# A two-block decoder on one core: the last expert's tail, zero products ahead of two waits, and an earlier memory load

## The chip, the core and the metric

The kernel runs on one core of a Trainium2 chip. TensorE (PE in the rows) multiplies and writes into PSUM; VectorE (DVE), ScalarE (ACT) and GpSimd (POOL) compute beside it, SyncE (SP) issues most of the DMA transfers. Each engine works through its own queue in order, and the engines meet at semaphores. The metric is the time of one execution in microseconds. TensorE's clock has two levels, 1.2 and 2.4 GHz; the profile gives the granted share of the full clock.

## The reference

Two blocks, one behind the other, on 256 tokens of 1024 channels in f32. The first has two layers: attention (sliding window and stick-breaking) in layer 0 and a gated linear recurrence (HGRN) in layer 1, each followed by cross attention to a memory of 256 rows and by a feed-forward block with a short convolution. The second has a pooling mixer with a feed-forward block, then sparse attention with a mixture of eight experts. What the change touches, cut down:

```python
for l in range(DEPTH):                                     # first block
    x = x + mixer_l(rms_norm(x, norm_mix[l]))              # l = 1: hgrn2_mixer, ends in "@ w_out"
    mem_n = rms_norm(mem, norm_mem[l])                     # the memory, normalised for this layer
    x = x + memory_cross_attention(rms_norm(x, norm_cross[l]), mem_n, ...)
    x = x + conv_ffn(rms_norm(x, norm_ffn[l]), ...)
h = pool_mixer(x, pool_w, pool_scale)                      # second block: window means minus x, @ w_grp
x = layer_norm(ALPHA * x + h); x = layer_norm(ALPHA * x + swiglu(x))
x = layer_norm(ALPHA * x + nsa_mixer(x))
for e in range(N_EXPERTS):                                 # two experts for each token
    y = y + combine[:, e:e + 1] * swiglu(xt, w_gu[e], w_down[e])
x = layer_norm(ALPHA * x + y)
```

## The kernel before

Channels lie on the 128 partitions, tokens on the free axis, so the activations `x` are 8 blocks of 128x256. All weights come as one stream of 1 MB **slots** (128x2048), which SyncE loads into six `raw` buffers, each as soon as the slot that had it is used. f32 products are made of three products of rounded operands: ScalarE rounds a slot to its high half (`split_hi`, L561, into one of four `whi` buffers), VectorE subtracts it for the low half (`split_lo`, L1807, `wlo`, in place of the raw slot), and TensorE forms high x high, high x low and low x high (L1019 to L1021; for the experts L1648 to L1650). Activations are halved in the same way into `hh` (high) and `hl` (low). The order on each engine is written out by hand; ScalarE rounds four slots ahead of TensorE (`DEPTH`), and behind each slot stands what belongs to the stage. `slot_used` counts the slots that TensorE is through with.

**Zero products.** `keep_warm(bank, n)` (L1026) issues n products of a zero matrix, 256 columns each, into a PSUM bank that nobody reads; they stand ahead of a wait of TensorE.

**The memory load.** The rows of the memory are loaded once for each layer into the work blocks W(24) to W(31) (L689, on ScalarE's queue). In layer 1 these blocks hold the recurrence's output gate before. ScalarE ends the recurrence with `out_squares`, `out_log`, `out_rstd` and `out_round`, four quarters each; the last act as the high halves for `hg_out`, a projection of four slots. Behind them it loads the constants of the pool stage, waits until all four quarters of `hg_out`'s input are there (`h_ready`), loads the memory, waits for it, and squares it (L694); VectorE folds the squares (L1864), and TensorE sums them over the partitions (`folded_norm_pe`, L1105) behind the second slot of `hg_out`. VectorE then normalises the memory and halves it (L2087, L2089) for the slots of keys, which follow `hg_out`.

**The pool stage.** Behind the feed-forward of layer 1 TensorE has no weights' work until VectorE has formed the window sums and the first quarter's halves (L2416 to L2432, L1902). Ahead of that wait stand 24 and 20 zero products (L1458, L1465). Then come 4 x 12 products of the mixer, and the column sums of the layer norm (L1099).

**The tail of the experts.** The few-token branch is the one that runs. For each expert TensorE forms the gate and up products, the down products, and spreads the output back to the tokens (`few_spread`, L1694 and L1695). The output is kept in two halves, the high one by ScalarE (`few_keep_y`, L959) once all slots of the expert are used, the low one by VectorE (L2655), and the spreading waits for it (`y_kept`). As the roundings run four slots ahead, the last expert's down loop rounds four slots of zeros that the stream ends with, its padding, and which no product reads.

## Time and profile before

| | |
|---|---|
| median of 3 runs | 2410.12 us (2408.43 to 2411.41) |
| the profiled execution's own time | 2409.01 us |
| its span, first to last instruction | 2407.10 us |
| TensorE busy | 2329.9 us, 97% of the span |
| VectorE, ScalarE busy | 1894.5 us (79%), 1346.4 us (56%) |
| mean granted clock of TensorE | 0.991 |
| recurrence's end and `hg_out` | about 600 to 638 us of the span |
| pool stage | about 950 to 984 us |
| behind the last expert's products | 2379.7 us to the end |

The profile is of one execution, and times in rows count from its span's start. Busy time says how much an engine worked, not whether others waited; that is read from the waits and the timelines.

### The profile page before, as it was taken

To read this page: it belongs to the slowest core of one execution; us is meant where nothing else is said; L and a number is where in the kernel's file an instruction comes from. 1 tells how busy PE (TensorE), PEld (TensorE's weight loads), DVE (VectorE), ACT (ScalarE), POOL (GpSimd) and SP (SyncE) were. 2 spreads that over 40 slices of the span, in tenths; PEclk is the share of its full clock that TensorE was granted. 3 is DMA by queue.
4 is the path that set the end of the run, shared out by engine and by line. 5 is a ranking of instruction groups with operands and counts; after the bars stand their busy time and mean duration, and the time that the engine had idled before them with its cause. 6 is when DMAs were issued, how large, how long until landed. Compare 5 with 4: busy or idle time off the path is not lost.

```text
span 2407.1 us, 37033 instructions
## 1 busy us (share of the span) xinstructions
PE 2329.9 (97%) x15383; PEld 2112.7 (88%) x15383; DVE 1894.5 (79%) x2094; ACT 1346.4 (56%) x1320; POOL 2.4 (0%) x8
## 2 busy tenths in 40 slices
PE   9899999999999999999998899999999999999997
PEld 9699999999999999999997778888888888888886
DVE  6786896887877969554567579988998989898897
ACT  5555333454453334433426357776777677777775
POOL 0000000000000000000000000000000000000000
PEclk9999999999999999999999999999999999999999
DMA  6143454542434454455331259999999999999995
GB/s 254 53 174 124 143 187 179 184 141 106 149 141 140 177 187 162 170 177 191 136 115 40 71 218 374 374 360 344 359 376 358 346 358 376 357 343 358 374 360 218
DMA packets 163415, 556.85 MB, mean 231 GB/s; under 512 B 8752, under 2 KB 8880, under 8 KB 124976
## 3 DMA queue, kind: packets, MB, share of 16 engines
q1 hardware_dynamic: 162048, 547.45, 62.2%
q10 hardware_dynamic: 1008, 6.49, 0.7%
q8 instruction: 125, 2.05, 0.3%
q0 software_dynamic: 192, 0.52, 0.1%
q14 instruction: 42, 0.34, 0.1%
HBM read 552.86 MB, written 1.05 MB: 230 GB/s over the span
## 4 chain that ended last, share of the span: by engine, by line
PE 70%; DVE 3%; ACT 3%; issue 1%; DMA 1%; DVEq 0%; ACTq 0%; SPq 0%
PE ps L1648 12%; PE ps L1650 12%; PE ps L1649 12%; PE ps L1019 8%; PE ps L1021 8%; PE ps L1020 8%; PE ps L1156 2%; ACT whi L561 1%; PE ps L1099 1%; PE ps L1414 1%; PE ps L1627 1%; DMA raw<-stream 1%; DVE wlo L1807 0%; PE ps L1694 0%; DVE x L2668 0%
## 5 line engine op out<-in xcount | busy, mean ns | idle before, releaser
L1807 DVE TENSOR_TENSOR wlo<-raw,whi 128x2048 fp32r<-128x2048 f32 x519 | 1186.9, 2289 | 256.1 <-ACT whi L561 195.5
L561 ACT ACTIVATE whi<-raw 128x2048 fp32r<-128x2048 f32 x519 | 993.7, 1916 | 573.3 <-PE ps L1021 350.0
L1019 PE MATMUL ps<-hh,whi 128*128 128x256 f32 x2080 | 596.6, 287 | 11.5 <-DVE hl L1902 7.1
L1020 PE MATMUL ps<-hl,whi 128*128 128x256 f32 x2080 | 591.1, 284 | 0.0
L1021 PE MATMUL ps<-hh,wlo 128*128 128x256 f32 x2080 | 590.9, 284 | 0.0
L1019 PEld LDWEIGHTS ps<-hh,whi 128*128 128x128 f32 x2080 | 401.9, 193 | 14.5 <-DVE hl L1902 7.2
L1020 PEld LDWEIGHTS ps<-hl,whi 128*128 128x128 f32 x2080 | 402.0, 193 | 0.4
L1021 PEld LDWEIGHTS ps<-hh,wlo 128*128 128x128 f32 x2080 | 401.7, 193 | 0.0
L1648 PE MATMUL ps<-whi,hh 128*128 128x512 f32 x896 | 358.2, 400 | 2.0 <-DVE hl L2619 2.0
L1650 PE MATMUL ps<-wlo,hh 128*128 128x512 f32 x896 | 350.8, 392 | 0.0
L1649 PE MATMUL ps<-whi,hl 128*128 128x512 f32 x896 | 349.6, 390 | 0.0
L1020 PE MATMUL ps<-alo,whi 128*128 128x256 f32 x720 | 203.7, 283 | 0.0
L1650 PEld LDWEIGHTS ps<-wlo,hh 128*128 128x128 f32 x896 | 168.6, 188 | 37.0
L1648 PEld LDWEIGHTS ps<-whi,hh 128*128 128x128 f32 x896 | 168.6, 188 | 34.7 <-DVE hl L2619 2.2
L1649 PEld LDWEIGHTS ps<-whi,hl 128*128 128x128 f32 x896 | 169.0, 189 | 33.2
L1648 PE MATMUL ps<-whi,ahi 128*128 128x512 f32 x448 | 177.7, 397 | 0.0
L1650 PE MATMUL ps<-wlo,ahi 128*128 128x512 f32 x448 | 175.3, 391 | 0.0
L1649 PE MATMUL ps<-whi,alo 128*128 128x512 f32 x448 | 174.7, 390 | 0.0
L1019 PE MATMUL ps<-ahi,whi 128*128 128x256 f32 x528 | 149.4, 283 | 0.0
L1021 PE MATMUL ps<-ahi,wlo 128*128 128x256 f32 x528 | 149.4, 283 | 0.0
L1020 PEld LDWEIGHTS ps<-alo,whi 128*128 128x128 f32 x720 | 138.1, 192 | 0.3
L671 ACT ACTIVATE work<-work 128x256 f32<-128x256 f32 x44 | 18.5, 420 | 175.7 <-DVE work L2038 175.7
(359 smaller groups left out, 2668.9 us busy)
## 6 DMA issues: line engine op xcount, KB each, us to landing
raw<-stream SPq DMA_DIRECT2D x519, 1024.0 KB, 5.5
work<-w_in ACTq DMA_DIRECT2D x1, 2240.0 KB, 8.7
stage<-stage_consts ACTq DMA_DIRECT2D x4, 512.0 KB, 4.1
work<-mem_in ACTq DMA_DIRECT2D x2, 1024.0 KB, 5.8
x<-x_in SPq DMA_DIRECT2D x1, 1024.0 KB, 4.9
out<-x SPq DMA_DIRECT2D x4, 256.0 KB, 2.3
const<-consts SPq DMA_DIRECT2D x1, 548.5 KB, 9.4
work<-work POOLq DMA_DIRECT2D x4, 128.0 KB, 2.7
```

The costliest lines, as they stand in the source:

```text
L561: nc.scalar.activation(whi[hi_at(g, odd)][:, :], raw[g % RAWS][:, :], ACT.Copy).then_inc(hi_ready, 1)
L1019: mm(out_ap, hi_w, hi_x, start=start, stop=False, **kw)
L1020: mm(out_ap, hi_w, lo_x, start=False, stop=False, **kw)
L1021: return mm(out_ap, lo_w, hi_x, start=False, stop=stop, **kw)
L1099: last = mm(ps[:, bank, 0:BLK], C("ones"), src[:, b * BLK:(b + 1) * BLK], start=(b == 0), stop=(b == NB - 1))
L1156: return nc.tensor.transpose(dst, src, ident)
L1414: last = mm(ps[:, 4 + col // 4, (col % 4) * P:(col % 4 + 1) * P], keys[:, ks * P:(ks + 1) * P], queries[:, qs * P:(qs + 1) * P], start=Tru ...
L1627: last = mm(to, tokens[:, tt * 1024 + n * P:tt * 1024 + (n + 1) * P], takes[:, tt], start=part == 0 and tt == 0, stop=part == 1 and tt == 1)
L1648: mm(out_ap, hi_x, hi_w, start=start, stop=False, **kw)
L1649: mm(out_ap, lo_x, hi_w, start=False, stop=False, **kw)
L1650: return mm(out_ap, hi_x, lo_w, start=False, stop=stop, **kw)
L1807: V.tensor_tensor(wlo[g % RAWS][:, :], raw[g % RAWS][:, :], whi[hi_at(g, odd)][:, :].bitcast(F32), ALU.subtract).then_inc(lo_ready[g % RAW ...
```

## The change

Four edits. The load of the memory becomes a function of its own; layer 0 calls it where it stood, layer 1 behind `out_round(1)`, without the wait for `h_ready`. `past_last` leaves out the four roundings of the padding on ScalarE and on VectorE; SyncE still loads the padding. The zero products ahead of pool become 58 + 20, and 40 new ones stand ahead of the wait for the last output.

```diff
+        def past_last(e, part, s):
+            return e == EXPERTS - 1 and part == 1 and s + DEPTH >= PHASES["moe_down1"].n
...
+            def load_memory():
+                act.dma_start(W(24, 8), mem_in).then_inc(mem_loaded, 16)
...
             def xa_act(layer, before):
                 u0, kv = XA_U[layer], PHASES[f"kv{layer}"]
-                act.wait_ge(h_ready, QUARTERS * (2 + 6 * layer))
-                act.dma_start(W(24, 8), mem_in).then_inc(mem_loaded, 16)
+                if layer == 0:
+                    act.wait_ge(h_ready, QUARTERS * 2)
+                    load_memory()
...
             out_log(3)
             out_round(1)
+            load_memory()
             out_rstd(3)
             out_round(2)
             out_round(3)
...
                         if s == 1:
                             few_keep_hi(e, q)
-                        split_hi(down.g + s + DEPTH, e, e % 2)
+                        if not past_last(e, part, s):
+                            split_hi(down.g + s + DEPTH, e, e % 2)
...
             ffn_pe(1, 12, norm=7, idle=18)
-            keep_warm(7, 24)
+            keep_warm(7, 58)
...
                 for e in range(EXPERTS):
                     few_expert(e)
+                keep_warm(7, 40)
                 pe.wait_ge(y_kept, EXPERTS)
...
-                            split_lo(down.g + s + DEPTH, e, e % 2)
+                            if not past_last(e, part, s):
+                                split_lo(down.g + s + DEPTH, e, e % 2)
```

ScalarE at the end of the recurrence, before: `work` holds the normalised output and the memory, `hh` its high half, `hf` squares; behind a row stands what it waits for.

```order
L583 ACTIVATE hh<-work 128x512 [waits norm_scaled]
L874 ACTIVATE work<-work 128x512 [waits hg_ln]
L870 ACTIVATE work<-ps,const 128x512 [waits hg_osum]
L583 ACTIVATE hh<-work 128x512 [waits norm_scaled]
L874 ACTIVATE work<-work 128x512 [waits hg_ln]
L583 ACTIVATE hh<-work 128x512 [waits norm_scaled] x2
L896 DMA stage<-stage_consts 128x1024
L689 DMA work<-mem_in 128x2048 [waits h_ready]
L694 ACTIVATE hf<-work 128x512 [waits mem_loaded]
```

The same place now (lines are those of the changed kernel):

```order
L587 ACTIVATE hh<-work 128x512 [waits norm_scaled]
L883 ACTIVATE work<-work 128x512 [waits hg_ln]
L879 ACTIVATE work<-ps,const 128x512 [waits hg_osum]
L587 ACTIVATE hh<-work 128x512 [waits norm_scaled]
L691 DMA work<-mem_in 128x2048
L883 ACTIVATE work<-work 128x512 [waits hg_ln]
L587 ACTIVATE hh<-work 128x512 [waits norm_scaled] x2
L906 DMA stage<-stage_consts 128x1024
L703 ACTIVATE hf<-work 128x512 [waits mem_loaded]
```

The load has moved ahead of one exponential, two roundings and the load of the constants, and has lost its wait; the squaring still waits for it.

ScalarE at the end of the last expert, before: `whi` are the high halves of slots, `ahi` that of the activations, `few_r` that of the output.

```order
L953 ACTIVATE ahi<-ps 128x256 [waits few_turned]
L561 ACTIVATE whi_62<-raw_52 128x2048 [waits slot_used,raw_loaded3]
L561 ACTIVATE whi_63<-raw_53 128x2048 [waits slot_used,raw_loaded4]
L561 ACTIVATE whi_64<-raw_54 128x2048 [waits slot_used,raw_loaded5]
L561 ACTIVATE whi_61<-raw_49 128x2048 [waits slot_used,raw_loaded0]
L561 ACTIVATE whi_62<-raw_50 128x2048 [waits slot_used,raw_loaded1]
L561 ACTIVATE whi_63<-raw_51 128x2048 [waits slot_used,raw_loaded2]
L959 ACTIVATE few_r<-ps,small 128x1024 [waits spread_out,slot_used]
```

And now:

```order
L987 ACTIVATE work<-ps 128x256 [waits few_tok,slot_used]
L963 ACTIVATE ahi<-ps 128x256 [waits few_turned]
L565 ACTIVATE whi_64<-raw_50 128x2048 [waits slot_used,raw_loaded1]
L565 ACTIVATE whi_61<-raw_51 128x2048 [waits slot_used,raw_loaded2]
L963 ACTIVATE ahi<-ps 128x256 [waits few_turned]
L565 ACTIVATE whi_62<-raw_52 128x2048 [waits slot_used,raw_loaded3]
L565 ACTIVATE whi_63<-raw_53 128x2048 [waits slot_used,raw_loaded4]
L969 ACTIVATE few_r<-ps,small 128x1024 [waits spread_out,slot_used]
```

The last four roundings are gone, and the high half of the output follows the last slot that is used; VectorE's queue has lost its four subtractions in the same way.

TensorE at the same place now, where `few_r` are the output's halves and the spreading matrix; before, the row of zeros was not there:

```order
L1659 MATMUL ps<-whi_63,ahi 128x512
L1660 MATMUL ps<-whi_63,alo 128x512
L1661 MATMUL ps<-wlo_59,ahi 128x512
L1037 MATMUL ps<-zero 128x256 x40
L1705 MATMUL ps<-few_r 128x256
L1706 MATMUL ps<-few_r 128x256
```

The 40 zero products stand between the last product of the experts and the first of the last spreading.

## Rows read from the trace of the kernel before

**Rows 1.** TensorE's waits: engine, line, releaser: us in total, times, longest.
```profile
PE ps L1019 <- DVE hl L1902: 7.1, 4, 4.2
PE ps L1694 <- DVE few_r L2655: 5.7, 1, 5.7
PE ps L1105 <- DVE hf L1864: 3.3, 1, 3.3
```

**Rows 2.** Busy time by stretch, all engines; PEclk is the granted clock.
```profile
626.00:628.00 2.00, 2.00 (x11) 2.00 (x10) 2.00 (x3) 0.89 (x2) 0.00 (x0) 0.50 0.00 0
...
2386.00:2388.00 2.00, 2.00 (x11) 2.00 (x11) 0.45 (x1) 0.00 (x0) 0.00 (x0) 0.50 0.03 8
```

**Rows 3.** Timeline of ScalarE at the memory load: start, duration, line [idle before].
```profile
609.85 0.64 ACT L583 ACTIVATE hh<-work 128x512 fp32r<-128x512 f32 x1
...
611.86 0.34 ACTq L896 DMA_DIRECT2D stage<-stage_consts  x1
613.24 0.34 ACTq L689 DMA_DIRECT2D work<-mem_in  x1
620.14 2.19 ACT L694 ACTIVATE hf<-work 128x512 f32<-128x512 f32 x4 [7.66 <-DMA work<-mem_in]
```

**Rows 4.** Timeline of TensorE around the sum behind the second slot.
```profile
621.33 0.28 PE L1021 MATMUL ps<-hh,wlo 128*128 128x256 f32 x1
624.90 1.22 PE L1105 MATMUL ps<-hf,const 128*128 128x256 f32 x2 [3.30 <-DVE hf L1864]
...
626.13 0.41 PE L1020 MATMUL ps<-hl,whi 128*128 128x256 f32 x1
...
628.40 0.28 PE L1019 MATMUL ps<-hh,whi 128*128 128x256 f32 x1
...
638.47 0.28 PE L1019 MATMUL ps<-alo,whi 128*128 128x256 f32 x1
```

**Rows 5.** The two memory loads: ns of issue, and us to landing (min, median, max).
```profile
L689 ACTq DMA_DIRECT2D work<-mem_in x2: 334/334/335, 123.6 to 613.2; - x2
...
DMA to landing us min/median/max: 4.8/5.8/6.9
```

**Rows 6.** Timeline of VectorE: the memory's squares folded, the last low half.
```profile
622.37 2.48 DVE L1864 TENSOR_TENSOR hf<-hf 128x512 f32<-128x512 f32 x4 [5.79 <-ACT hf L694]
...
636.68 0.69 DVE L2089 TENSOR_TENSOR ahi<-work,alo 128x512 fp32r<-128x512 f32 x1
```

**Rows 7.** Timeline of TensorE at the pool stage.
```profile
950.79 5.44 PE L1026 MATMUL ps<-zero 128*128 128x256 f32 x44
960.44 0.58 PE L1019 MATMUL ps<-hh,whi 128*128 128x256 f32 x1 [4.21 <-DVE hl L1902]
...
968.82 3.62 PE L1099 MATMUL ps<-x,const 128*128 128x256 f32 x16
```

**Rows 8.** Timeline of VectorE at the pool stage: last low quarter, slot rounding.
```profile
963.06 0.69 DVE L1902 TENSOR_TENSOR hl<-hf,hh 128x512 fp32r<-128x512 f32 x1 [0.16 <-ACT hh L583]
...
969.99 2.29 DVE L1807 TENSOR_TENSOR wlo<-raw,whi 128x2048 fp32r<-128x2048 f32 x1
```

**Rows 9.** Stretches at the kernel's start, zero products alone (PE, weight loads, DVE).
```profile
4.00:8.00 4.00, 4.00 (x24) 4.00 (x24) 0.00 (x0) 1.00 1.02 422
8.00:12.00 4.00, 4.00 (x36) 4.00 (x35) 0.00 (x0) 1.00 1.00 416
```

**Rows 10.** Timeline of ScalarE behind the last expert.
```profile
2381.69 1.10 ACT L959 ACTIVATE few_r<-ps,small 128x1024 fp32r<-128x1024 f32 x1
```

**Rows 11.** Timeline of VectorE behind the last expert.
```profile
2384.03 1.28 DVE L2655 SCALAR_TENSOR_TENSOR few_r<-ps,small,few_r 128x1024 fp32r<-128x1024 f32 x1
```

**Rows 12.** Timeline of TensorE from the last product to the sums.
```profile
2379.27 0.39 PE L1650 MATMUL ps<-wlo,ahi 128*128 128x512 f32 x1
2385.36 0.58 PE L1694 MATMUL ps<-few_r 128*128 128x256 f32 x1 [5.70 <-DVE few_r L2655]
...
2390.24 3.62 PE L1099 MATMUL ps<-x,const 128*128 128x256 f32 x16
```

## The prediction

> **What bounds the kernel now.** The page comes first: TensorE is busy nearly throughout, so time can only be won where it stands still, or where it runs at the lower of its two clocks (1.2 GHz instead of 2.4). The list of TensorE's waits names three places that the change touches [rows 1]: 5.7 us before the last spreading, 4.2 us (the longest of four) before the mixer's products of the pool stage, and 3.3 us before the sum of squares behind the second slot of `hg_out`. Behind such gaps the granted clock is 0.50 [rows 2]. For each place I then read the timeline of TensorE and of the engines that it waits for; the reader is to see in them who is late, and how far apart products start.
>
> **The memory load.** ScalarE issues the load at 613.24, behind that of the stage's constants at 611.86; it lands 6.88 us later, at 620.14. The four squarings then take 2.19 us [rows 3], VectorE's folding 2.48 us [rows 6], and the sum starts at 624.90, 4.76 us behind the landing. TensorE was through with its second slot at 621.33 + 0.12 = 621.45 [rows 4].
>
> In the change the load stands right behind the rounding that begins at 609.85 and lasts 0.64 us, ahead of the constants, and without a wait of its own; I put its issue at 609.9 to 610.5, the start and the end of that rounding. Its landing comes 4.8 to 6.9 us after, the two that the trace shows for this load [rows 5], at 614.7 to 617.4, and the sum may start at 619.4 to 622.1: before TensorE is free, or at worst 0.65 us after. I take the former, since the 1 MB loads of the weights, which share the DMA engines, start again only when the first slot frees a buffer, at 621.45 - 48 x 0.12 = 615.7. So the gap goes, and the lower clock with it. The price is read from TensorE's rows: the second product behind the sum starts at 626.13, the thirteenth at 628.40, and between them the clock comes back. Sum and first product took 1.23 us (624.90 to 626.13) at the lower clock and take half of that, 0.61, at the full one; eleven products more at 0.12 us are 1.32 us. The thirteenth then starts at 621.45 + 0.61 + 1.32 = 623.38: 628.40 - 623.38 = **5.02 us** [rows 4].
>
> Does something else hold then? VectorE does not win all of it: its rounding after next waits for a ScalarE rounding that itself waits for the end of the second slot. I put its gain at 4 us. TensorE asks next for the memory's low halves; their last quarter was ready at 636.68 + 0.69 = 637.37 [rows 6], and the slot that begins with them started at 638.47 [rows 4]. Moved by 4 and by 5 us that is 633.4 and 633.4, and the slot comes to the last quarter only after three others of 12 x 0.12 = 1.44 us each. So 4.3 us are left.
>
> Behind the load stand two roundings and the last exponential ahead of them. The issue itself takes 0.33 us of ScalarE's queue [rows 5], and the activation ahead of it runs 0.64 us, so I take it as hidden; if the queue stood still for it, the last quarters of `hg_out`'s input would come up to 0.33 us later. The Trainium skill (Advanced Engine Details and Errata, Sequencer Loop) says that further engine instructions can be read and queued while the sequencer works on a control instruction. By that rule the term is 5.0 us, by the full row it would be 4.7; no row of before has a load between two activations of which the second is ready, to show which. The bounds of the term are 4.0 (a late landing and the 0.33 us together) and 5.1 us.
>
> **The zero products ahead of pool.** Today 44 of them run from 950.79 for 5.44 us; TensorE then waits 4.21 us for the first low quarter and starts the mixer's 48 products at 960.44, 26 of them at the lower clock; the sums behind them start at 968.82 [rows 7]. Of 0.12 us each, (5.44 - 0.28) / 43, the 78 end at 950.79 + 78 x 0.12 = 960.15, 0.3 us before the quarter is ready, and hold nothing up. The 48 products then take 48 x 0.12 = 5.76 us and 0.1 us for the first: the sums start at 966.30 and not at 968.82, **2.52 us** earlier. The quarters are there: the last one ends at 963.06 + 0.69 = 963.75 [rows 8] and is asked for at 960.5 + 3 x 1.44 = 964.9. VectorE's additions follow in the same order as before, and its slot rounding between them and the norm (2.29 us from 969.99 [rows 8]) would end at about 969.7, just ahead of the sums' end at 966.3 + 3.6 = 969.9. The bounds are 2.0 (that rounding or a quarter 0.5 us late) and 2.6 us.
>
> Do zero products keep the clock up? At the start of the kernel TensorE has nothing else: 24 of them fall into 4 to 8 us, 36 into the next 4 us [rows 9]. So the clock even rises on them alone.
>
> **The tail.** The last product of the experts starts at 2379.27 and ends 0.39 us later [rows 12]. ScalarE still rounds padding slots, each behind its load, and keeps the high half of the last output only at 2381.69, for 1.10 us [rows 10]; VectorE keeps the low half at 2384.03, for 1.28 us [rows 11]; the spreading starts at 2385.36, after a gap of 5.70 us [rows 12]. Four roundings on each of the two engines go; the padding's loads stay, and run beside. ScalarE and VectorE are then idle when the last product ends: the high half is kept from 2379.7 to 2380.8, the low half from 2380.9 to 2382.2. That alone would bring the spreading 3.2 us forward. But the 40 zero products stand ahead of the wait. They start 0.23 us after the last product, at 2379.50, and end 40 x 0.12 = 4.80 us later, at 2384.30: they cover the wait and outlast it by 2.1 us. The spreading starts 1.06 us earlier than before. Behind it stood, up to the end of the sums, 2390.24 + 3.62 - 2385.36 = 8.50 us [rows 12], of which the spreading at the lower clock [rows 2]. At the full clock it is 16 x 0.12 = 1.92 for the spreading, 8 x 0.12 = 0.96 for the zero products behind it and 3.62 for the sums, 6.50: 2.00 less. VectorE's additions do not hold the sums, since its first pair is done 1.3 us after half the spreading, before the sums ask. Sum of the tail: 1.06 + 2.00 = **3.06 us**, with bounds of 2.0 (half a microsecond worse at two places) and 4.0.
>
> **The sum.** 5.02 + 2.52 + 3.06 = 10.6 us, by the bounds 8.0 to 11.7. The profiled execution took 2409.01 us, 1.91 us of it around its span of 2407.10; it would become 2398.4. It lies 1.1 us below the median of the three runs (2410.12) and inside them (2408.43 to 2411.41). Against the mean of all four, 2409.7, the sum gives 2399.1; I say **2399**. A difference under 0.2% (4.8 us) is about what a measurement of this kernel cannot tell from none.
>
> **The rivals.**
> - The memory load is not what ends the wait: it lands as late as before because it meets the weights' loads, or another input of the next slots is late by as much. For it: 6.9 us for the one load against 4.8 for the other [rows 5]. Against it: the load's queue has nothing else before the constants. Then 10.6 - 5.0 = 5.6 us remain, 2404.
> - The zero products give nothing: what they gain in clock the low quarters, the additions or their own number take back. For it: the 0.3 and the 0.2 us that are left at pool are thin. Then 5.0 us of the load and 1.1 us of the tail remain, 6.1, or 2403.6.
> - Slower: a stretch of zero products alone falls to the lower clock, 0.213 us each. The 78 then end at 950.79 + 16.6 = 967.4, 7.0 us after the quarter is ready, the 40 at 2388.0, 2.7 us after the old start, and what follows is as slow as before. Less the 5.0 us of the load, that is 4.7 us slower, 2414. It decides from a pitch of 0.21 us on, where 118 products of 0.09 us more have eaten the 10.6. For it: 24 in the 4 us of the first row are 0.167 us each. Against it: the 36 right behind at 0.111 [rows 9], and the 44 in 5.44 us at the very place [rows 7].
>
> **Chances.** The forecast has 0.78 (its own range, the bounds of the sum against the mean and 1.5 us of spread, is 2396.5 to 2403); the load without gain 0.08, the zero products without gain 0.06, slower 0.04; 0.04 is left for what I do not see. The first three end faster, but the two rivals by only 5.6 and 6.1 us, so that the spread decides, and I count half of them as no change. Faster by over 0.2%: 0.87; within 0.2%: 0.09; slower: 0.04. The range, 2396 to 2404, takes in both rivals at its upper end.
>
> **What the profile after would show.** Right: the load issued near 610 and landed before 617.5, and no wait of TensorE before the sum behind the second slot; no gap before the mixer's products and a granted clock of 1.00 through to the sums; the spreading 5.0 us behind the start of the last product (now 6.1), at a pitch of 0.12 us, and no rounding on ScalarE or VectorE behind the last real slot. Wrong: a gap left at one of the three places, a clock of 0.50 inside or behind the zero products, or a spreading more than 5.5 us behind the last product.

## The result and the profile after

The changed kernel takes 2403.54 us (median of 10 runs, 2400.44 to 2407.57), the kernel before beside it 2412.12 us (10 runs, 2408.43 to 2414.39). The ratio is 0.9967, with a 95% interval of 0.9957 to 0.9977: faster by 0.33%, some 8 us. The forecast was 10.6 us and 2399. The profiled execution took 2400.90 us, its span is 2398.9 us (before 2407.1); the two profiled executions differ by 8.11 us. The ten runs of the kernel before lie 2.4 us above the 2409.7 from which the forecast counted, so of the 4.5 us between 2399 and 2403.54 some 2.1 belong to the change.

Laid beside each other product by product, the two traces show where TensorE's lead grows. How much earlier the same product starts in the kernel after: 0.12 us in `hg_out` ahead of the sum, 5.20 behind it, 7.71 behind the mixer's products, 7.51 at the experts' last product, 8.57 at the first product of the last spreading, 9.00 at the sums behind it, and 8.12 at the end of the span.

**The memory load.** ScalarE's timeline of the kernel after at the recurrence's end (start, duration, engine and line; a `q` behind the engine means its queue; in brackets the idle time before and what ended it):

```profile
608.64 0.63 ACT L883 ACTIVATE work<-work 128x512 f32<-128x512 f32 x1
608.69 0.34 ACTq L691 DMA_DIRECT2D work<-mem_in  x1
609.16 0.69 ACT L879 ACTIVATE work<-ps,const 128x512 f32<-128x512 f32 x1
609.73 0.64 ACT L587 ACTIVATE hh<-work 128x512 fp32r<-128x512 f32 x1
610.26 0.63 ACT L883 ACTIVATE work<-work 128x512 f32<-128x512 f32 x1
...
613.40 2.19 ACT L703 ACTIVATE hf<-work 128x512 f32<-128x512 f32 x4 [1.03 <-DMA work<-mem_in]
```

The load is issued at 608.69 instead of 613.24 [rows 3], ahead of the two activations that stand before it in the queue (609.16, and the rounding at 609.73). Both of these start as far behind the one at 608.64 as without the load. The squares start 4.71 us behind the issue. TensorE at the second slot's end:

```profile
621.21 0.28 PE L1032 MATMUL ps<-hh,wlo 128*128 128x256 f32 x1
621.33 0.60 PE L1116 MATMUL ps<-hf,const 128*128 128x256 f32 x2
621.57 0.47 PE L1030 MATMUL ps<-hh,whi 128*128 128x256 f32 x1
```

The sum follows the slot without a gap, where 3.3 us of standing still and a clock of 0.50 stood before [rows 2, 4].

**The pool stage.** TensorE's zero products ahead of the mixer's products, the first of these, and the first of the sums behind them:

```profile
945.61 9.52 PE L1037 MATMUL ps<-zero 128*128 128x256 f32 x78
...
955.25 0.39 PE L1030 MATMUL ps<-hh,whi 128*128 128x256 f32 x1
955.48 0.28 PE L1031 MATMUL ps<-hl,whi 128*128 128x256 f32 x1
...
961.11 1.24 PE L1110 MATMUL ps<-x,const 128*128 128x256 f32 x5
```

From the first zero product to the sums it is 961.11 - 945.61 = 15.50 us; before it was 968.82 - 950.79 = 18.03 [rows 7].

**The tail.** TensorE's timeline behind the experts' last product:

```profile
2371.77 0.39 PE L1661 MATMUL ps<-wlo,ahi 128*128 128x512 f32 x1
2371.99 4.96 PE L1037 MATMUL ps<-zero 128*128 128x256 f32 x40
2376.79 0.28 PE L1705 MATMUL ps<-few_r 128*128 128x256 f32 x1
...
2378.58 0.28 PE L1706 MATMUL ps<-few_r 128*128 128x256 f32 x1
2380.18 1.22 PE L1037 MATMUL ps<-zero 128*128 128x256 f32 x8 [1.31 <-issue]
2381.23 3.62 PE L1110 MATMUL ps<-x,const 128*128 128x256 f32 x16
```

The spreading starts 5.02 us behind the start of the last product (before 6.09 [rows 12]) and runs at 0.12 us each. Then stands a gap of 1.31 us that was not there before. It is put down to "issue", which means that the engine waited for nothing that the profile shows as a releaser. The waits of TensorE in this stretch name it in the same way:

```profile
PEld ps L1037 <- issue: 1.5, 1, 1.5
PE ps L1037 <- issue: 1.3, 1, 1.3
```

What TensorE's queue does there is found under the line of the branch `with pe.If(few_flag(pe))`: the jump past the other branch, that for many tokens. The record of that line, of the kernel before and of the one after (its executions, min, median and max of their durations in ns, first and last start in us). Before:

```profile
L1734 PEldq COMPARE_BRANCH  x2: 92/1750/3407, 1390.1 to 2385.4; - x2
```

And after:

```profile
L1745 PEldq COMPARE_BRANCH  x2: 92/1822/3553, 1382.7 to 2376.6; - x2
```

The first execution, into the branch, takes 0.09 us. The second, at its end, takes 3.4 us before and 3.55 us after. It starts within 0.2 us of the spreading. The spreading has 16 products, and in all the profiles below 15 to 17 products still have to start when the jump begins. Before, at 0.21 us each, the spreading lasted 3.4 us and hid the jump; now it lasts 1.9 us and does not.

**The end of the output.** SyncE stores the output in four transfers. Their time from issue to landing, before:

```profile
DMA to landing us min/median/max: 2.2/2.3/2.3
```

And after:

```profile
DMA to landing us min/median/max: 2.2/2.3/3.1
```

The last one lands 0.9 us later (3.15 us behind its issue instead of 2.27). In its time the DMA queues show one packet of 8 KB for an instruction queue, which the kernel before does not have there (stretch from 2394 us to the end):

```profile
q1 hardware_dynamic: 550, 1.00, 53.8%
q14 instruction: 1, 0.01, 0.4%
```

### The profile page after: what moved, and what is told of

Same layout as the page of the kernel before. It is cut to its first block, busy times and chain, and to the rows that moved or that the text cites. A ratio compares the mean times of both kernels' runs of the same rounds, so it can differ in the third digit from the quotient of the medians.

```text
span 2398.9 us, 37169 instructions
## 1 busy us (share of the span) xinstructions
PE 2333.6 (97%) x15457; PEld 2116.2 (88%) x15457; DVE 1885.4 (79%) x2090; ACT 1338.0 (56%) x1316; POOL 2.4 (0%) x8
## 4 chain that ended last, share of the span: by engine, by line
PE 71%; DVE 3%; ACT 3%; issue 1%; DVEq 0%; ACTq 0%
PE ps L1659 12%; PE ps L1661 12%; PE ps L1660 12%; PE ps L1030 9%; PE ps L1032 8%; PE ps L1031 8%; PE ps L1167 2%; ACT whi L565 1%; PE ps L1110 1%; PE ps L1425 1%; PE ps L1638 1%; PE ps L1037 1%; PE ps L1705 0%; DVE wlo L1819 0%; DVE small L1975 0%
## 5 line engine op out<-in xcount | busy, mean ns | idle before, releaser
L1030 PEld LDWEIGHTS ps<-hh,whi 128*128 128x128 f32 x2080 | 400.2, 192 | 10.6 <-issue 5.7
```

What stands on the lines that cost most here:

```text
L1030: mm(out_ap, hi_w, hi_x, start=start, stop=False, **kw)
```

## The experiments

Single edits at the tail move 2400 us by a thousandth, and elsewhere in the kernel the clock differs from run to run. So the runs are compared in their traces from the start of the experts' last product on; the timed ratios stand beside that. The table is worked out from the timelines; starts and the end are us behind the start of that product, "jump lasts" and "store to end" (from the last store's issue to the end of the span) are durations in us.

| kernel | spreading starts | jump lasts | sums start | store to end | end of span | ratio to before (95%) |
|---|---|---|---|---|---|---|
| before | 6.09 | 3.41 | 10.96 | 2.67 | 27.80 | |
| after | 5.02 | 3.55 | 9.47 | 3.56 | 27.18 | 0.9967 (0.9957 to 0.9977) |
| z40_alone | 5.98 | 3.74 | 10.91 | 2.66 | 27.74 | 1.0005 (0.9995 to 1.0014) |
| pad_alone | 2.91 | 3.77 | 7.86 | 3.56 | 25.58 | 0.9993 (0.9982 to 1.0003) |
| zeros20 | 2.91 | 3.65 | 7.75 | 3.56 | 25.47 | 0.9971 (0.9960 to 0.9982) |
| zeros0 | 2.91 | 3.84 | 7.94 | 3.54 | 27.32 | 0.9967 (0.9955 to 0.9979) |
| no_else20 | 2.91 | none | 5.87 | 3.90 | 23.93 | one run |
| own_if | 11.40 | 5.65 | 14.25 | 3.53 | 31.95 | 0.9993 (0.9980 to 1.0005) |
| own_if20 | 8.49 | 6.24 | 11.73 | 3.56 | 29.45 | 0.9985 (0.9976 to 0.9994) |
| early_nopad | 3.03 | 3.72 | 7.50 | 3.58 | 25.23 | 0.9958 (0.9941 to 0.9974) |
| in16 | 3.33 | 3.35 | 6.29 | 3.54 | 23.99 | 0.9961 (0.9947 to 0.9975) |
| zeros20_shift | 2.91 | 3.43 | 7.52 | 2.67 | 24.35 | one run |
| zeros20_shift_timed | 2.91 | 3.59 | 7.68 | 2.67 | 24.50 | 0.9944 (0.9931 to 0.9957) |
| in16_shift | 3.75 | 3.77 | 6.70 | 2.66 | 23.52 | 0.9951 (0.9938 to 0.9963) |
| in16_13_shift | 5.23 | 3.73 | 8.09 | 2.68 | 24.93 | 0.9960 (0.9948 to 0.9972) |
| mem_alone | 6.14 | 3.37 | 11.10 | 2.67 | 27.94 | 0.9988 (0.9976 to 0.9999) |
| pool_alone | 5.97 | 3.31 | 11.17 | 2.67 | 28.00 | 0.9993 (0.9979 to 1.0007) |

The theory: the gap is the rest of the jump, so what the full clock saves in the spreading is not passed on. The rivals: the delay belongs to a fixed time or to the padding's loads; or the clock counts after all and the gap has another cause.

### Fewer zero products at the tail

```diff
-                keep_warm(7, 40)
+                keep_warm(7, 20)
```

> The changed kernel with 20 zero products instead of 40 ahead of the wait for the last output. Theory (the jump): in the changed kernel TensorE's jump over the other branch begins with the first product of the last spreading and lasts 3.5 us, so 1.3 us of the gap behind the spreading is the rest of the jump. The 20 zero products end at about 2374.4, the output is kept at 2374.6, so the spreading and the jump start 1.9 to 2.0 us earlier (5.0 becomes 3.0 us behind the start of the last product), the gap of 1.3 to 1.5 us behind the spreading stays, and the profiled span falls from 2398.9 to 2397.0. Rival (the delay belongs to something at a fixed time, such as the padding's loads on the DMA engines): the spreading starts earlier, the zero products behind it do not, the gap grows to 3.3 us and the span stays at 2398.9.

Measured: the spreading starts at 2.91, the jump with it, a gap stays behind the spreading, and the sums start 1.72 us earlier than in the changed kernel. The gap moved with the spreading, so it does not belong to a fixed time. The span itself is 2400.7 us where 2397.0 was expected, as TensorE reaches the last product 3.4 us later, by a lower clock in stretches that the edit does not touch.

```diff
-                keep_warm(7, 40)
```

> The changed kernel with no zero products ahead of the wait for the last output. Theory (the jump): TensorE stands still for 2.7 us and then spreads at the lower clock, at 0.21 us each, but the 3.4 us of the spreading lie under the jump of 3.5 us, so the sums behind start only 0.2 to 0.4 us later than with 20 zero products: span 2397.3, faster than the changed kernel by 1.6 us. Rival (the clock counts, as the prediction had it): 2.0 us later than with 20 zero products, as slow as the changed kernel, span 2398.9 or more.

The sums start at 7.94, 0.2 us later than with 20 zero products. But the ground given for it was wrong in this run: the spreading ran at the full clock here, after 2.5 us of standing still, and the clock fell only later, in the sums. The stretches of this run by busy time (columns: length, then busy us and instructions of PE, PEld, DVE, ACT and POOL, then the granted clock, the share of the DMA engines, and GB/s):

```profile
2376.00:2378.20 2.20, 2.10 (x16) 1.96 (x16) 0.83 (x3) 1.28 (x1) 0.00 (x0) 1.00 0.05 11
2378.20:2381.00 2.80, 0.99 (x8) 0.93 (x8) 1.70 (x3) 0.00 (x0) 0.00 (x0) 1.00 0.03 9
2381.00:2384.00 3.00, 3.00 (x10) 2.46 (x9) 0.00 (x0) 0.00 (x0) 0.00 (x0) 0.52 0.01 3
```

The end is 1.85 us later than with 20 zero products, all but 0.2 of it behind the start of the sums. Where the lower clock falls decides what it costs: in the sums it moved the end, in the spreading, under the jump, it cost the sums nothing, as the run without the padding alone shows below.

### The spreading behind the jump

```diff
-                keep_warm(7, 40)
-                pe.wait_ge(y_kept, EXPERTS)
-                few_spread(EXPERTS - 1, 0, 5)
-                few_spread(EXPERTS - 1, 1, 3)
             with pe.Else():
...
+            keep_warm(7, 40)
+            with pe.If(few_flag(pe)):
+                pe.wait_ge(y_kept, EXPERTS)
+                few_spread(EXPERTS - 1, 0, 5)
+                few_spread(EXPERTS - 1, 1, 3)
             keep_warm(7, 8)
```

> The changed kernel with the wait for the last output and the last spreading taken out of the few-token branch, behind the other branch and the 40 zero products, in a branch of their own that has no other side. The work is the same. Theory (the jump): TensorE's long jump now begins some 16 products ahead of the end of the experts' products, lies under them and the 40 zero products, and the zero products and sums follow the spreading without the gap of 1.3 us: span 2397.5, 1.4 us less than the changed kernel. Rival (the gap has another cause): the gap stays and the span stays at 2398.9.

> As the kernel with the spreading in a branch of its own, with 20 zero products instead of 40. Theory (the jump): both gains add, 1.9 us from the earlier start and 1.4 us from the gap: span 2395.5. If the jump is then no longer covered (20 zero products are 2.4 us, the products ahead of them 3.6 us, against a jump of 3.5 us) a gap of up to 1 us stands ahead of the spreading. Rival (another cause): no faster than with 20 zero products alone, 2397.0 by the theory of the jump, 2398.9 by that of a fixed time.

Both missed: the spans are 2403.9 and 2406.2 us. The gap behind the spreading is gone, as the theory had it, but the jump became longer and lay ahead of the zero products. TensorE in the run with 40:

```profile
2371.93 0.39 PE L1661 MATMUL ps<-wlo,ahi 128*128 128x512 f32 x1
2373.81 0.97 PE L1037 MATMUL ps<-zero 128*128 128x256 f32 x6 [1.48 <-issue]
2376.82 6.68 PE L1037 MATMUL ps<-zero 128*128 128x256 f32 x34 [2.04 <-issue]
```

The jump began 3.8 us ahead of the last product's start and took 5.65 us (6.24 in the other run). Its fetch of 16 KB of code started 3.3 us behind the jump's start (3.7 in the other run), where it is 1.2 us in the changed kernel. In these 4 us the loads of the padding keep the DMA engines busy (columns as above, their share is the last but one; in the other run it is 0.95 and 0.79):

```profile
2368.00:2370.00 2.00, 2.00 (x11) 1.65 (x10) 0.00 (x0) 0.00 (x0) 0.00 (x0) 1.00 0.85 315
2370.00:2372.00 2.00, 2.00 (x11) 1.59 (x9) 0.00 (x0) 0.00 (x0) 0.00 (x0) 1.00 0.62 254
```

A second fetch, six zero products behind the jump's target, cost another 2.04 us, and then the clock fell, so that 34 zero products took 6.68 us. The suspicion is that the padding's loads hold up the fetch of the jump; `early_nopad` below tests it.

### Each part of the tail alone, and the two other edits alone

```diff
+                keep_warm(7, 40)
                 pe.wait_ge(y_kept, EXPERTS)
```

> The kernel before with one edit: 40 zero products ahead of the wait for the last output. The padding is still rounded, so the output is kept as late as before, 6.0 us behind the start of the last product, and the zero products (4.8 us) cover most of the wait. By the prediction's step (what stands behind the spreading at the full clock takes 6.5 instead of 8.5 us) the sums start 2.0 us earlier, span 2405.1. By the theory of the jump (3.5 us from the start of the spreading, whatever its pitch) the spreading takes 0.12 us each instead of 0.21, a gap of 1.3 to 1.5 us opens behind it, and the sums start 0.2 to 0.4 us earlier, span 2406.8.

This run isolates the step of the forecast. Its trace is within 0.3 us of that of the kernel before up to the experts' last product. The spreading starts 0.11 us earlier, at the full clock, and the whole gain is eaten:

```profile
2379.34 4.95 PE L1026 MATMUL ps<-zero 128*128 128x256 f32 x40
2388.97 1.22 PE L1026 MATMUL ps<-zero 128*128 128x256 f32 x8 [1.71 <-issue]
```

The sums start at 10.91 instead of 10.96, and the timed ratio is 1.0005. The 2.0 us of the forecast are not there.

```diff
-                        split_hi(down.g + s + DEPTH, e, e % 2)
+                        if not past_last(e, part, s):
+                            split_hi(down.g + s + DEPTH, e, e % 2)
```

(and the same for `split_lo`)

> The kernel before with one edit: the padding is not rounded, no zero products at the tail. By the theory of the jump the spreading starts 2.9 instead of 6.1 us behind the last product, and the sums 3.0 us earlier (as in the run with no zero products: at the full clock for the spreading, at the lower one for a part of the sums, 1.6 us). If fewer instructions on VectorE and ScalarE are what brings an instruction fetch into the last transfer of the output, that transfer ends 3.55 us behind its issue instead of 2.67, 0.9 us later: together the span falls by 0.5 us, to 2406.6. If the late end was chance, it stays at 2.67 and the span falls by 1.4 us, to 2405.7.

The sums start 3.10 us earlier and the span's end comes 2.22 us earlier behind the last product, the other 0.88 being the store's. The lower clock fell into the spreading here, whose last product starts 3.07 us behind its first, under a jump of 3.77, and cost nothing at the sums (columns as above):

```profile
2386.00:2389.00 3.00, 3.00 (x16) 3.00 (x15) 1.29 (x2) 1.21 (x1) 0.00 (x0) 0.53 0.04 8
```

The span is 2408.5 us all the same, as this run reached the last product 3.6 us later than the kernel before, by stretches that lie ahead of everything that the edit takes away.

```diff
             out_round(1)
+            load_memory()
             out_rstd(3)
```

(and the old load and its wait left out in layer 1, as in the whole change)

> The kernel before with one edit: the second layer's load of the memory put ahead of the two roundings. By the prediction the term is 5.0 us, span 2402.1, with no wait before the sum behind the second slot. Rival: a later wait takes a part back and the gain is under 4 us, span above 2403.1. The output's last transfer: 2.67 us from issue to end if the fetch comes from the padding's edit, as no instruction of VectorE is gone here.

```diff
-            keep_warm(7, 24)
+            keep_warm(7, 58)
```

> The kernel before with one edit: 58 instead of 24 zero products ahead of pool's wait. By the prediction 2.5 us from the full clock, span 2404.6. Rival: the longer stretch of zero products ends behind the quarter or later work holds, gain under 1 us, span above 2406.1. The output's last transfer as in the kernel before, 2.67 us from issue to end.

Product by product against the kernel before, the load alone brings TensorE 5.09 us forward between the second slot and the next (from 1.25 us behind to 3.84 ahead), and the zero products alone 2.53 us between the zero products and the sums (from 0.40 to 2.93). In the changed kernel the two are 5.08 and 2.52. The spans are 2408.3 and 2406.2 us, where 2402.1 and 2404.6 were expected. In both runs the last store is as quick as before (2.67 us to the end), so the late store comes with the padding's edit.

The timed ratio of the load alone is 0.9988 (0.9976 to 0.9999), 2.9 us where the trace shows 5.09 at the place; that of the zero products alone is 0.9993 (0.9979 to 1.0007), 1.7 us and not told from none. The profiled run of the load alone lost 5.9 us again between 985 and 1346 us, by the clock. The stretches 1150 to 1260 and 1260 to 1420 us in the kernel before (columns as above):

```profile
1150.00:1260.00 110.00, 106.51 (x858) 103.76 (x857) 66.16 (x84) 39.96 (x39) 1.16 (x2) 0.98 0.36 127
1260.00:1420.00 160.00, 141.24 (x1100) 119.10 (x1099) 102.51 (x245) 75.69 (x182) 1.03 (x2) 0.96 0.20 69
```

And in this run:

```profile
1150.00:1260.00 110.00, 106.67 (x829) 103.98 (x829) 64.03 (x84) 37.09 (x37) 1.17 (x2) 0.94 0.34 118
1260.00:1420.00 160.00, 140.88 (x1083) 118.24 (x1083) 99.66 (x241) 74.42 (x181) 1.03 (x2) 0.94 0.20 67
```

These stages have many short waits of TensorE, and which of them end in the lower clock differs from run to run. Whether an edit that moves them in time shifts that on the average was not settled.

The sizes at the two places also depend on the profile that stands for the kernel before. In the four profiles with the old zero products ahead of pool, the time from the first of them to the sums is 18.03, 17.95, 16.97 and 16.98 us (before, `z40_alone`, `pad_alone`, `mem_alone`); in the thirteen with the edit it is 15.5. In `pad_alone` it is 966.80 - 949.82:

```profile
949.82 5.44 PE L1031 MATMUL ps<-zero 128*128 128x256 f32 x44
959.47 0.58 PE L1024 MATMUL ps<-hh,whi 128*128 128x256 f32 x1 [4.21 <-DVE hl L1907]
966.80 3.62 PE L1104 MATMUL ps<-x,const 128*128 128x256 f32 x16
```

The wait is 4.21 us in each, but 15 to 26 of the 48 products run at the lower clock. At the memory load, from the second slot's last product to the 45th product behind the sum, it is 10.90, 10.88, 9.79 and 10.55 us (before, `z40_alone`, `pad_alone`, `pool_alone`), and 5.82 with the edit. So the zero products ahead of pool are worth 1.5 to 2.5 us and the load 4.0 to 5.1.

### The jump taken away, the code's length restored, and the jump hidden

The first of these leaves out TensorE's code from `with pe.Else():` to the end of that branch, and has 20 zero products.

> The changed kernel with 20 zero products at the tail and without TensorE's code for the other branch (that for many tokens, which this input does not take); left out is that branch alone, so nothing that runs is missing. Theory (the jump over the other branch): there is nothing to jump over, the zero products behind the last spreading follow it at once, at 4.9 us behind the last product instead of 6.7, and the sums start at 6.0 instead of 7.75. Rival (the gap belongs to something else, such as the end of a stretch of products): gap and sums stay as with 20 zero products.

```profile
2375.35 0.28 PE L1706 MATMUL ps<-few_r 128*128 128x256 f32 x1
2375.47 1.11 PE L1037 MATMUL ps<-zero 128*128 128x256 f32 x8
2376.42 1.89 PE L1110 MATMUL ps<-x,const 128*128 128x256 f32 x8
```

The gap is gone, and the branch's line has one execution left, of 0.08 us. The sums start at 5.87, 1.88 us earlier than with the jump (one profile). This shows that the gap is the jump.

```diff
-                keep_warm(7, 40)
+                keep_warm(7, 20)
...
                             if not past_last(e, part, s):
                                 split_lo(down.g + s + DEPTH, e, e % 2)
+                            else:
+                                V.memset(small[:, 628 + s % 4:629 + s % 4], 0.0)
```

> The changed kernel with 20 zero products at the tail and, in place of each of VectorE's four roundings that are left out, a memset of one unused column, so that VectorE's code is as long as in the kernel before. If the later end of the output comes from where VectorE's code now ends (an instruction fetch of 8 KB that falls into the last transfer), that fetch comes earlier again, and the last transfer ends 2.67 us behind its issue instead of 3.55: 0.9 us less. Rival (it is ScalarE's shorter code, or the times at which the two engines end): it stays at 3.55.

The last store lands 2.3 us behind its issue again, and no fetch falls into it; the last fetch of that queue comes at 12.7 instead of 23.7 us behind the last product. ScalarE's code is as short as in the changed kernel, so the 0.9 us came from VectorE's code being four instructions shorter.

The next two have both branches again; this input takes the one for few tokens, as in every run here. In the first the flag is kept (`several = few_flag(pe)`) for a second branch, six zero products stand between the two, and SyncE leaves out the padding's loads in the few-token case:

```diff
-            for g in range(SLOTS, STREAM):
-                load(g, g)
+            with sp.If(few_flag(sp)):
+                pass
+            with sp.Else():
+                for g in range(SLOTS, STREAM):
+                    load(g, g)
...
+            keep_warm(7, 6)
+            with pe.If(several):
+                pe.wait_ge(y_kept, EXPERTS)
```

> The changed kernel with the last spreading in a branch of its own behind the other branch (the flag is kept from the first branch), 6 zero products between them, and the padding's loads left out where no engine rounds the padding. The earlier run with a branch of its own showed a jump of 5.6 us from 3.8 us ahead of the last product's start, its fetch 2.4 us later than at the quiet tail. Theory (that fetch waits behind the padding's loads): without them the jump takes 3.4 to 3.8 us and ends before the last product does, the spreading starts 2.9 to 3.7 us behind the last product, the zero products follow it at once, and the sums start at 6.0 to 6.8, against 7.75 with 20 zero products in the old place. Rival (a jump ahead of the experts' last products is slow for another reason): it takes 5.6 us again, and the sums start no earlier than 8.

With the DMA engines quiet (a share of 0.04 in the first 2 us of the jump) it took 3.72 us from the same place, not 5.65, and its fetch started 1.0 us behind the jump's start. That was the disputed point; the run's other differences on TensorE, the kept flag and the number of zero products, act only behind the jump. The sums missed their range (7.50): six zero products left 2 us uncovered, the clock fell into the spreading, and here no jump hides that.

```diff
-                keep_warm(7, 40)
-                pe.wait_ge(y_kept, EXPERTS)
-                few_spread(EXPERTS - 1, 0, 5)
-                few_spread(EXPERTS - 1, 1, 3)
+                keep_warm(7, 16)
             with pe.Else():
...
+            with pe.If(several):
+                pe.wait_ge(y_kept, EXPERTS)
+                few_spread(EXPERTS - 1, 0, 5)
+                few_spread(EXPERTS - 1, 1, 3)
             keep_warm(7, 8)
```

> The changed kernel with 16 zero products instead of 40 as the end of the few-token branch, and the last spreading in a branch of its own behind the other one (the flag is kept from the first); the padding is loaded as before. The jump then begins with the first zero product, 0.2 us behind the last product, when the padding's loads have ended, and takes 3.5 to 3.8 us: the spreading starts at 3.8 to 4.1, and the zero products follow it at once; the sums start at 6.8 to 7.2. Rival (the fetch of the code behind takes a second wait, as in the earlier run with a branch of its own): a gap of some 2.3 us stands inside or ahead of the spreading and the sums start no earlier than 9.

The jump begins 0.2 us ahead of the last product's start and takes 3.35 us, so it lies under the zero products and the wait; the spreading starts at 3.33 and the sums at 6.29, both some 0.5 us ahead of their ranges, and the sums 3.2 us earlier than in the changed kernel. The second wait for code did not come.

### The full account, and a faster version

`in16_13_shift` has 16 zero products inside the branch, 13 behind the jump, and the memsets; `in16_shift` is `in16` with the memsets.

> The changed kernel with both suspects taken away and the spreading as late as before: 16 zero products as the end of the few-token branch, 13 behind the jump, then the last spreading in a branch of its own, and a memset for each rounding that VectorE leaves out. If the jump and the late instruction fetch are all that the forecast missed, the spreading starts at 4.9 to 5.1 us behind the last product, as in the changed kernel, the sums at 7.9 to 8.1 instead of 9.5, the last transfer of the output takes 2.67 instead of 3.55 us, and from the last product to the end of the span it is 24.7 us instead of 27.2, where the forecast (27.8 less 3.1) had 24.7. Rival (a third loss is hidden in the tail): over 25.2 us.

> As the run with 16 zero products inside the branch and the spreading behind the jump, and a memset for each rounding that VectorE leaves out. If the two causes are independent, their gains add: sums at 6.3 us behind the last product, last transfer 2.67 us, 23.1 us from the last product to the end, against 27.2 in the changed kernel; the time falls by 4 us against the changed kernel, 12 us (0.5%) against the one before. Rival (the fetch moves with the new code of TensorE): 24.0 us and 3 us.

> The changed kernel with 20 instead of 40 zero products and the memsets, now timed: 24.4 us from the last product to the end, as in its one look, 2.8 us less than the changed kernel and some 11 us (0.46%) less than the kernel before.

With the jump hidden, the code's length restored and the spreading at 5.23, it is 24.93 us from the last product to the end, where the forecast had 24.7; the spreading's later start is 0.2 of it. No third loss of more than 0.1 us remains. In `in16_shift` the two gains add, to 23.52 us; 23.1 was expected, and 0.4 us went to a jump of 3.77 us that ended behind the wait. The simple repair, 20 zero products and the memsets, has the lowest measured ratio, 0.9944 (0.9931 to 0.9957), 13.5 us under the kernel before and 0.23% under the changed kernel's ratio, though the two were timed in different sets of runs. It and `in16_shift` (0.9951) are not told apart.

## Why the prediction was wrong

**The memory load: the size right, the time of its issue not.** The term was 5.02 us; the same products lie 5.08 us earlier in the whole and 5.09 alone. The load was issued 1.2 us ahead of the range that the prediction gave, which put it between the start and the end of the rounding ahead of it. That rounding started only at 609.73; the load was issued 0.05 us behind the VectorE result for which the rounding waits (L2392, 607.95 + 0.69 = 608.64). It is so in the load alone (610.07 behind 610.02), and the constants and the load of the kernel before were issued 0.04 and 0.03 us behind the results that the queue waited for last. The early issue changed nothing in the term, as TensorE's second slot ends last either way. The issue cost ScalarE nothing. The Trainium skill (Advanced Engine Details and Errata, Sequencer Loop) says that further engine instructions can be queued while the sequencer works on a control instruction; this trace does not test it, since the issue was over at 609.03 and the first activation behind it starts at 610.26. Landing took 4.7 us, and nothing else held. That the size came out to 0.1 us is in part luck: against the other profiles with the old load it is 4.0 to 5.1.

**The zero products ahead of pool: right.** 2.52 us forecast, 2.52 measured against the profile from which the forecast was drawn (1.5 to 2.5 against the four, so the exact figure is luck). They ran at 0.12 us each for 9.5 us, the clock stayed at the full level, and the quarters and VectorE's additions did not hold the 48 products up. The rival of a lower clock on zero products alone fell. The rise that the prediction saw in [rows 9] stands there in the counts, 24 and 36; the granted clock reads 1.00 in both.

**The tail: wrong, 0.62 us measured instead of 3.06.** Of its two steps the first held: the spreading starts 1.07 us earlier (forecast 1.06). The second, "2.00 less" behind the spreading's start from the full clock, failed. The spreading did run at the full clock and took 1.9 us instead of 3.4, but the sums start only 0.43 us earlier against its start (4.45 us behind it instead of 4.88). The sum counted TensorE's products and left out its queue: behind the spreading stands the jump past the other branch, 3.4 us from about the start of the spreading, and it was just as long as the spreading at the lower clock. Where the jump is taken away or hidden and the clock stays up, the sums start 2.86 to 2.95 us behind the spreading's start (`no_else20`, `in16`, `in16_shift`, `in16_13_shift`), and the forecast's 1.92 + 0.96 is 2.88. The record of the jump was in the trace before, under the branch's line; no gap in TensorE's timeline pointed to it, as it was covered. The Trainium skill (Runtime: NRT & Kernel Launch, Instruction fetch mechanics) says that a taken branch whose target is not in the code that the engine holds must fetch it by DMA before it goes on. The trace agrees: 1.2 us behind the start of the changed kernel's jump a packet of 16 KB is moved for an instruction queue, in 0.93 us, and the jump ends 1.42 us behind it. The Trainium skill (Advanced Engine Details and Errata, Control Flow Timing) gives some 51 ns for a branch-always and 108 ns for a compare-and-branch. The 92 ns at the branch's entry are near that, the 3.4 us at its end are not, and the measurement decides.

The other 0.88 us of the tail lie in the last store, which no step of the prediction looked at: leaving out four roundings made VectorE's code shorter by four instructions, and a fetch of code that came during the last norm before (16.2 us behind the last product) now falls into the last store (25.4).

**The sum.** 5.08 + 2.52 + 0.62 = 8.22 us; with 0.12 us won ahead of the first place and a net 0.20 lost between 1280 and 1340 us, in stretches that the change leaves alone, it is the 8.12 us by which the span ends earlier. The 2.4 us that are missing against 10.6 are about the tail's 1.57 (2.00 less 0.43) and 0.88. The bound of 2.0 us for the tail was too high, because "half a microsecond worse at two places" was not drawn from a row.

**The rivals.** None came true. The zero products at the tail did give nothing, but by none of the ways that were named (quarters, additions, their own number): in `z40_alone` the sums start 0.05 us earlier. That the measured 2403.54 us meets the 2403.6 of that rival is chance, since the zero products ahead of pool gave their 2.52 us and the kernel before took 2.4 us more than assumed. None of the signs of being wrong appeared: the new gap lies behind the spreading, at none of the three places. Of the signs of being right, "the spreading 5.0 us behind the last product at a pitch of 0.12 us" was right and yet did not carry the gain, since it stops short of the sums.

## What to carry to other kernels

When a stretch of an engine's work is to become shorter, look at what its queue does beneath it: a jump or a fetch of code that the slow work just hides becomes the next wait, and is found under the line of the branch, not in the waits of before. Give zero products only the length of the wait that they cover; here 20 in place of 40 started the spreading 2.1 us earlier, the jump with it. Taking instructions out of one engine's code can move a fetch onto a transfer at the end, so compare the last store's landing too.

## What the runs showed of the hardware

- A taken jump past a long branch cost TensorE's queue 3.3 to 3.8 us with quiet DMA engines (a share of 0.04 or less): about 1.0 us to the fetch, 0.9 to 1.5 us for its 16 KB, and 1.4 us to go on (fourteen profiles). With the DMA engines at a share of 0.62 to 0.95 in its first 4 us it cost 5.6 and 6.2 us.
- The jump begins when 15 to 17 products ahead of it still have to start (sixteen profiles), whether they are spreading, zero products or the experts' own.
- A DMA on ScalarE's queue was issued 0.03 to 0.05 us behind the semaphore result that the queue had waited for last, up to 1.04 us ahead of the start of the activation before it (four issues in three profiles).
- After a gap of 2.5 us the spreading ran at the full clock in one run, and the clock fell some 5 us after the spreading's start, in the sums (zeros0); after the same gap it fell inside the spreading in another (pad_alone).
- With one packet of 8 KB for an instruction queue in the time of the last store, the end of the span came 0.9 to 1.2 us later behind that store's issue (3.5 to 3.9 us instead of 2.7), in all nine kernels with the shorter code of VectorE; with the four memsets, and in the kernels with the padding's roundings, no packet fell there and the end came 2.7 us behind the issue each time.
